# A two-layer decoder trunk on eight cores: the first loads and the orders of work are remade

**Profiler page.** The page is one execution under the profiler, slowest core; times in us unless marked ns, Lnnn a source line. Parts: engine busy times, 40 slices in busy tenths (PEclk is TensorE's granted clock), DMA queues, the critical chain, the costliest instruction groups (busy, mean ns, idle before and its releaser), DMA issues.

```text
span 4127.4 us, 65334 instructions; the slowest of 8 cores (4116.0 to 4127.4 us)
## 1 busy us (share of the span) xinstructions
PE 3994.8 (97%) x21150; PEld 1904.0 (46%) x21560; DVE 2605.8 (63%) x3147; ACT 1744.0 (42%) x3229; POOL 1004.5 (24%) x1411
## 2 busy tenths in 40 slices
...
GB/s 154 161 137 163 153 144 90 119 163 126 168 193 105 109 109 70 66 114 120 88 112 115 96 123 97 64 70 93 128 84 153 82 124 86 84 72 82 132 86 57
DMA packets 201022, 463.60 MB, mean 112 GB/s; under 512 B 105520, under 2 KB 121136, under 8 KB 177584
## 3 DMA queue, kind: packets, MB, share of 16 engines
...
...
HBM read 426.93 MB, written 95.62 MB: 127 GB/s over the span
## 4 chain that ended last, share of the span: by engine, by line
PE 93%; DVE 2%; DMA 2%; issue 2%; ACT 1%; another core or an unknown queue 0%; DVEq 0%; ACTq 0%; POOL 0%; SPq 0%; POOLq 0%
PE ps L896 59%; PE ps L1110 15%; PE ps L927 8%; PE ps L1091 5%; PE ps L949 2%; DMA xT<-xpT 1%; PE ps L939 1%; PE ps L1033 1%; PE ps L982 1%; DMA wr<-wpk 0%; DMA se<-smix 0%; DVE tw L1499 0%; ACT ar L1196 0%; PE ps L862 0%; PE ps L963 0%
## 5 line engine op out<-in xcount | busy, mean ns | idle before, releaser
L896 PE MATMUL ps<-xT,wr 128*128 128x512 bf16 (+1 forms) x12535 | 2591.8, 362 | 74.5 <-DMA wr<-wpk 19.7
L896 PEld LDWEIGHTS ps<-xT,wr 128*128 128x128 bf16 x12816 | 1193.9, 98 | 1405.8 <-issue 88.0
L1267 ACT ACTIVATE tw<-ps,prm 128x1024 f32<-128x1024 f32 (+1 forms) x460 | 462.5, 1005 | 605.1 <-PE ps L896 592.1
L1110 PE MATMUL ps<-ar 128*128 128x512 bf16 x2845 | 626.9, 379 | 6.5 <-DVE x_tok L1371 3.5
L1646 DVE SCALAR_TENSOR_TENSOR tw<-ps,prm,tw 128x1023 f32<-128x1023 f32 (+1 forms) x460 | 473.2, 1029 | 213.7 <-ACT fcl L1283 104.5
L1231 ACT ACTIVATE tb<-ps,prm 128x1024 bf16<-128x1024 f32 (+1 forms) x200 | 215.9, 1079 | 686.5 <-PE ps L896 669.7
L1648 DVE SCALAR_TENSOR_TENSOR tw<-ps,prm,tw 128x1022 f32<-128x1022 f32 (+1 forms) x460 | 474.2, 1031 | 48.0
L1767 POOL TENSOR_TENSOR ar<-tw 128x1024 bf16<-128x1024 f32 (+1 forms) x230 | 425.3, 1850 | 307.1 <-ACT tw L1298 257.5
L1712 POOL DMA_DIRECT2D wr<-wscr x198 | 110.7, 559 | 1591.8 <-PE ps L896 636.9
L1110 PEld LDWEIGHTS ps<-ar 128*128 128x128 bf16 x2904 | 283.6, 98 | 345.2 <-issue 4.0
L927 PE MATMUL ps<-ar,wr 128*128 128x512 bf16 (+1 forms) x1704 | 383.3, 363 | 7.1 <-ACT ar L1203 5.8
...
## 6 DMA issues: line engine op xcount, KB each, us to landing
wr<-wscr POOLq DMA_DIRECT2D x108, 1024.0 KB, 5.4
...
```

Source lines behind the costliest of these rows:

```text
L896: r = e.matmul(ps[:, b + h // 512, 0:m], lhsT=W[:, kc, c0:c0 + 128], rhs=self.xT[:, kc, t0 + h:t0 + h + m], start=(kc == 0), stop=(kc == 7))
L1110: r = e.matmul(ps[:, b + ch, :], lhsT=self.ar[:, 11 + jl, t * 128:(t + 1) * 128], rhs=self.ar[:, jl, ch * 512:(ch + 1) * 512], start=(jl = ...
L1267: e.activation(c, P, AF.Identity, bias=self.p_fcb(l, col), scale=self.p_fcw(l, 2, col)).then_inc(*sg("act_up").up(s))
```

**Starting point.**

| what | value |
|---|---|
| time, median of 3 runs | 4131.33 us |
| profiled execution, own time | 4129.27 us |
| its span | 4127.4 us |
| PE busy | 3994.8 us (97%) |
| DVE / ACT / POOL busy | 2605.8 / 1744.0 / 1004.5 us |
| chain that ended last | PE 93%, DVE 2%, DMA 2%, issue 2% |
| HBM read / written | 426.93 / 95.62 MB |

**Reference program.**

```python
h = x @ w_in                     # q 512, k 128, v 128, gu 512, gv 512, sb 512, sc 512, sh 512 columns
attn = swa_attend(q, k, v)       # window 128, 8 q heads, 2 kv heads, ALiBi bias, sinks
gm   = gu * (tril(gmlp_ws) @ layer_norm(gv) + gmlp_bs)      # chunks of 128 positions, 4 groups
scv  = sb * causal_dwconv(sc * sh, mixconv_w)
gates = sigmoid(x @ w_gate + b_gate)                        # three branches of 1024
merged = gates[0] * (attn @ p_attn) + gates[1] * (gm @ p_gmlp) + gates[2] * (scv @ p_conv)
x = layer_norm(ALPHA * x + merged @ w_o)
a, g = split(causal_dwconv(x @ w_up, ffn_conv_w) + ffn_conv_b)   # 2 x 2816 columns
x = layer_norm(ALPHA * x + (silu(g) * a) @ w_down)
```

**Change tried.**

- The first weight piece (q) is stored column block by column block and loaded in four transfers of 256 KB with a semaphore each; product `fm:q:c` waits for its own block alone.
- In the first group x's second half (B, 1 MB) is loaded as two quarters C (tokens 512 to 767) and D (768 to 1023) of 512 KB each, from a second copy of the input; q's and k's products for them are made for each quarter.
- SyncE's tables wait for D instead of for piece 0; the spatial weights and masks wait for table 1 also. The write-backs of pieces 0 and 1 wait for S of x.
- The fp32 spatial weights and masks land in rows of x_tok (6, 7, 8) instead of in ar; those rows of x are loaded after `wst`. The first scores no longer wait for `wst`.
- The PLAN strings of all groups are remade, in the order of steps and in the PSUM banks; of the 1157 steps of PLAN[0, 0] 940 keep their order against each other, of the 1222 of PLAN[0, 1] 1054, and in the plans of the later groups all but 4 to 10 steps do; there nearly all that differs is the numbers of the banks.

```diff
-SPAN = {"A": (0, 512), "B": (512, 512), "AB": (0, 1024), "S": (1024, 128)}
+SPAN = {"A": (0, 512), "B": (512, 512), "C": (512, 256), "D": (768, 256), "AB": (0, 1024), "S": (1024, 128)}
 PLAN[0, 0] = """
-xt:A wload:0 wload:1 xt:B xt:S wload:2 fm:q:0:A@0 wback:0 gprep fm:q:1:A@1 fe:q:0:A fm:q:2:A@0 fe:q:1:A wback:1
-fm:q:3:A@1 fe:q:2:A fm:k:0:A@0 fe:q:3:A kv:0@1 fe:k:0:A kv:1@2 kvd:0 kv:2@3 kvd:1 kv:3@4 kvd:2 as:0:1@6 kvd:3 as:1:0@0
-as:1:1@2 fm:q:0:B@5 fm:q:1:B@4 fe:q:0:B fm:q:2:B@5 fe:q:1:B fm:q:3:B@4 fe:q:2:B fm:k:0:B@5 fe:q:3:B fm:q:0:S@4
-fe:k:0:B fm:q:1:S@5 fe:q:0:S fm:q:2:S@4 fe:q:1:S fm:q:3:S@5 fe:q:2:S fm:k:0:S@4 wback:2 fe:q:3:S kv:4@5 fe:k:0:S
-kv:5@4 kvd:4 kv:6@5 kvd:5 kv:7@4 kvd:6 kv:8@5 kvd:7 wload:3 sck kvd:8 kve:8 fm:gu:0:AB@4 tabE fe:gu:0:AB fm:gu:0:S@4
+xt:A wload:0 wload:1 xt:C xt:D xt:S wload:2 fm:q:0:A@0 fm:q:1:A@1 fe:q:0:A fm:q:2:A@0 fe:q:1:A fm:q:3:A@1 fe:q:2:A
+fe:q:3:A fm:k:0:A@0 kv:0@1 fe:k:0:A kv:1@2 kvd:0 kv:2@3 kvd:1 fm:q:0:C@4 kvd:2 fm:q:1:C@5 fe:q:0:C fm:q:2:C@4 fe:q:1:C
+fm:q:3:C@5 fe:q:2:C fm:k:0:C@4 fe:q:3:C wback:0 fm:q:0:D@5 wback:1 fe:k:0:C fm:q:1:D@4 fe:q:0:D fm:q:2:D@5 fe:q:1:D
+fm:q:3:D@4 fe:q:2:D fm:k:0:D@5 fe:q:3:D fm:q:0:S@4 fe:k:0:D fm:q:1:S@6 fe:q:0:S fm:q:2:S@7 fe:q:1:S fm:q:3:S@0
+fe:q:2:S fm:k:0:S@1 wback:2 fe:q:3:S kv:3@2 fe:k:0:S kv:4@3 kvd:3 as:0:1@4 kv:5@2 kvd:4 kv:6@3 kvd:5 kv:7@6 kvd:6
+as:1:0@0 ax:0:1 kv:8@7 kvd:7 as:1:1@2 ax:1:0 kvd:8 fm:gu:0:AB@4 gprep ax:1:1 kve:8 tabE fm:gu:0:S@6 fm:gu:1:AB@0
+am:0:1 fe:gu:0:AB am:1:0 fe:gu:0:S pv:0@2 am:1:1 fe:gu:1:AB as:2:0@4 as:2:1@6 pn:0 wload:3 sck ax:2:0 pv:1@0
...
     def w_here(self, s):
 
+        if s[:4] == ("fm", 0, 0, "q"):
+            return [self.dm("q%d" % s[4]).at((0, 0, 0))]
         return [self.dm("wr%d" % (self.pos[(s[1], s[2], p)] % NSLOT)).at((s[1], s[2], p)) for p in self.piece_of(s)]
...
             elif k == "wback":
...
+                if s[1] == 0:
+                    for c in range(4):
+                        e.wait_ge(*dm("q%d" % c).at((0, 0, 0)))
+                else:
+                    e.wait_ge(*dm("wr%d" % slot).at((g, l, p)))
+                if s[1] < 2:
+                    e.wait_ge(*dm("xtS").at(("xt", 0, "S")))
...
-                if (g, l) == (0, 0):
-                    e.wait_ge(*sg("dve_wst").at(1))
...
+                    if n == 0:
+                        for c in range(4):
+                            e.dma_start(out=wr[:, c * 1024:c * 1024 + 1024], in_=self.wpk[l, p, :, c * 1024:c * 1024 + 1024]
+                                        ).then_inc(*dm("q%d" % c).up(pc))
...
-                e.wait_ge(*dm("wr0").at((0, 0, 0)))
+                e.wait_ge(*dm("xtD").at(("xt", 0, "D")))
                 for i in range(3):
                     e.dma_start(out=self.tw(i), in_=self.tabs[i]).then_inc(*dm("tab%d" % i).up(s))
+                e.wait_ge(*dm("tab1").at(s))
                 for i in range(2):
                     e.dma_start(out=self.wst_f[i], in_=self.gwsk[i].rearrange("p (n t) -> p n t", t=128)).then_inc(*dm("wstf").up("wst"))
...
                     e.wait_ge(*sg("pe_kv").at(("kv", 0, 0, 7)))
+                    if t > 5:
+                        e.wait_ge(*sg("dve_wst").at(1))
```

More of the change, by code:

```diff
@@ new lines @@
+wload:7 gm:7@1 atr:4@6 fe:sb:3:S as:7:0@4 atc:4 ax:7:0 fm:sc:0:AB@4 gvs:8 am:6:1 gmn:6 xload:0 xload:1 xload:2 xload:3
+xload:4 xload:5 xload:6 xload:7 xload:8 pn:5 gm:8@0 fe:sc:0:AB as:7:1@6 fm:sc:0:S@2 gmn:7 fm:sh:0:AB@4 ax:7:1 gmn:8
+fe:sc:0:S wback:7 am:7:0 am:7:1 fm:sh:0:S@3 fe:sh:0:AB pv:6@0 fm:sc:1:AB@6 fe:sh:0:S cv:0:AB atr:5@2 fe:sc:1:AB
+fm:sc:1:S@3 pv:7@4 fm:sh:1:AB@6 atc:5 fe:sc:1:S cv:0:S pn:6 fm:sh:1:S@2 atr:6@3 fe:sh:1:AB fm:sc:2:AB@0 atc:6 pn:7
+fe:sh:1:S cv:1:AB fm:sc:2:S@4 fe:sc:2:AB fm:sh:2:AB@6 fe:sc:2:S atr:7@5 fm:sh:2:S@4 cv:1:S atc:7 fm:sc:3:AB@2
@@ new lines @@
+fe:sh:2:AB fe:sh:2:S cv:2:AB fm:sc:3:S@0 fe:sc:3:AB fm:sh:3:AB@6 wload:8 fe:sc:3:S fm:sh:3:S@1 gate:0:0:AB@4 cv:2:S
+wload:9 fe:sh:3:AB wback:8 fe:sh:3:S mst br:0:0:AB@2 cv:3:AB gte:0:0:AB gate:0:0:S@0 br:0:0:S@1 gate:0:1:AB@6 wback:9
+cv:3:S br:0:1:AB@4 ucout gte:0:0:S kvcar sffl:0 brm:0:0:AB gte:0:1:AB sffl:1 lnload:0 gate:0:1:S@0 br:0:1:S@6
+gte:0:1:S brm:0:0:S gate:1:0:AB@2 brm:0:1:AB wload:10 brm:0:1:S br:1:0:AB@4 gte:1:0:AB gate:1:0:S@1 brm:1:0:AB
+br:1:0:S@0 gte:1:0:S gate:1:1:AB@6 brm:1:0:S wback:10 br:1:1:AB@2 gte:1:1:AB gate:1:1:S@4 brm:1:1:AB br:1:1:S@5
@@ new lines @@
+gte:1:1:S gate:2:0:AB@0 wload:11 brm:1:1:S br:2:0:AB@6 gte:2:0:AB gate:2:0:S@2 brm:2:0:AB br:2:0:S@3 gte:2:0:S
+gate:2:1:AB@4 wback:11 brm:2:0:S br:2:1:AB@0 gte:2:1:AB gate:2:1:S@6 brm:2:1:AB br:2:1:S@7 gte:2:1:S gate:0:2:AB@2
+wload:12 brm:2:1:S br:0:2:AB@4 gte:0:2:AB gate:0:2:S@0 brm:0:2:AB br:0:2:S@1 gte:0:2:S gate:0:3:AB@6 brm:0:2:S
+wback:12 br:0:3:AB@2 gte:0:3:AB gate:0:3:S@4 brm:0:3:AB br:0:3:S@5 gte:0:3:S gate:1:2:AB@0 wload:13 brm:0:3:S
+br:1:2:AB@6 gte:1:2:AB gate:1:2:S@2 brm:1:2:AB br:1:2:S@3 gte:1:2:S gate:1:3:AB@4 wback:13 brm:1:2:S br:1:3:AB@0
@@ new lines @@
+gte:1:3:AB gate:1:3:S@6 brm:1:3:AB br:1:3:S@7 gte:1:3:S gate:2:2:AB@2 wload:14 brm:1:3:S br:2:2:AB@4 gte:2:2:AB
+gate:2:2:S@0 brm:2:2:AB br:2:2:S@1 gte:2:2:S gate:2:3:AB@6 wback:14 brm:2:2:S br:2:3:AB@2 gte:2:3:AB gate:2:3:S@4
+brm:2:3:AB br:2:3:S@5 gte:2:3:S gate:0:4:AB@0 wload:15 brm:2:3:S br:0:4:AB@6 gte:0:4:AB gate:0:4:S@2 brm:0:4:AB
+br:0:4:S@3 gte:0:4:S gate:0:5:AB@4 brm:0:4:S wback:15 br:0:5:AB@0 gte:0:5:AB gate:0:5:S@6 brm:0:5:AB br:0:5:S@7
+gte:0:5:S gate:1:4:AB@2 wload:16 brm:0:5:S br:1:4:AB@4 gte:1:4:AB gate:1:4:S@0 se:0 brm:1:4:AB br:1:4:S@1 gte:1:4:S
@@ new lines @@
+gate:1:5:AB@6 sffl:2 wback:16 brm:1:4:S br:1:5:AB@2 gte:1:5:AB gate:1:5:S@4 brm:1:5:AB br:1:5:S@5 gte:1:5:S
+gate:2:4:AB@0 wload:17 brm:1:5:S br:2:4:AB@6 gte:2:4:AB gate:2:4:S@2 brm:2:4:AB br:2:4:S@3 gte:2:4:S gate:2:5:AB@4
+wback:17 brm:2:4:S br:2:5:AB@0 gte:2:5:AB gate:2:5:S@6 brm:2:5:AB br:2:5:S@7 gte:2:5:S gate:0:6:AB@2 wload:18
+brm:2:5:S br:0:6:AB@4 gte:0:6:AB gate:0:6:S@0 brm:0:6:AB br:0:6:S@1 gte:0:6:S gate:0:7:AB@6 brm:0:6:S wback:18
+br:0:7:AB@2 gte:0:7:AB gate:0:7:S@4 brm:0:7:AB br:0:7:S@5 gte:0:7:S gate:1:6:AB@0 wload:19 brm:0:7:S br:1:6:AB@6
@@ new lines @@
+cy:0:g:B silu:0:B cy:1:a:B upt:1:g:B up:0:a:S@4 silu:1:A prod:0:B up:0:g:S@0 upe:2:a:AB up:2:g:AB@2 cy:1:g:B se:1
+upe:0:a:S upt:2:a:AB upe:0:g:S prod:1:A sffl:3 silu:1:B up:1:a:S@1 upe:2:g:AB prod:1:B up:1:g:S@5 up:3:a:AB@6
+upt:0:a:S cy:0:a:S upt:0:g:S upe:1:a:S wload:24 upt:2:g:AB cy:0:g:S upe:1:g:S fsts:0 silu:0:S prod:0:S xsc:0:0
+up:2:a:S@4 up:2:g:S@0 upe:3:a:AB xadd:0:0 upt:1:a:S up:3:g:AB@2 upt:1:g:S upe:2:a:S upt:3:a:AB cy:1:a:S upe:2:g:S
+cy:1:g:S silu:1:S prod:1:S silu:2:AB up:4:a:AB@6 upt:2:a:S prod:2:AB upe:3:g:AB upt:2:g:S upt:3:g:AB xsc:0:1 cy:2:a:S
@@ new lines @@
+wload:26 fsts:2 up:7:a:AB@0 prod:5:AB upe:6:g:AB upt:5:a:S upt:5:g:S upt:6:g:AB xsc:0:4 cy:5:a:S cy:5:g:S xadd:0:4
+silu:5:S up:6:a:S@4 upe:7:a:AB up:6:g:S@5 up:7:g:AB@2 upe:6:a:S upt:7:a:AB prod:5:S upe:6:g:S silu:6:AB up:8:a:AB@6
+prod:6:AB upe:7:g:AB upt:6:a:S upt:6:g:S upt:7:g:AB xsc:0:5 cy:6:a:S cy:6:g:S xadd:0:5 silu:6:S up:7:a:S@0 wback:25
+upe:8:a:AB up:7:g:S@1 up:8:g:AB@4 upe:7:a:S upt:8:a:AB prod:6:S se:4 upe:7:g:S silu:7:AB sffl:6 wload:27 fsts:3
+up:9:a:A@2 prod:7:AB upe:8:g:AB upt:7:a:S upt:7:g:S up:8:a:S@3 upt:8:g:AB xsc:0:6 up:9:g:A@6 cy:7:a:S cy:7:g:S
@@ new lines @@
+upt:10:a:S prod:10:A upe:10:g:S upt:9:g:B cy:10:a:S fsts:5 upe:10:a:B lnload:1 dn:0:1:0@2 cy:9:g:B upt:10:g:S
+upe:10:g:B cy:10:g:S upt:10:a:B silu:10:S prod:10:S silu:9:B upt:10:g:B cy:10:a:B wdb:0 wback:27 wback:28 prod:9:B
+dn:0:0:1 dn:0:1:1 cy:10:g:B dnr:0:0:1 se:6 dn:0:2:2@6 silu:10:B dnr:0:1:1 sffl:8 prod:10:B wback:29 dn:0:3:2@0
+dnr:0:2:2 dn:0:4:2@4 dnr:0:3:2 dn:0:5:2@2 dnr:0:4:2 dn:0:6:2@6 dnr:0:5:2 dn:0:7:2@0 dnr:0:6:2 dn:0:8:2@4 dnr:0:7:2
+up:11:a:AB@2 wd:1 dnr:0:8:2 up:11:g:AB@6 upe:11:a:AB upt:11:a:AB up:12:a:AB@0 upe:11:g:AB upt:11:g:AB up:11:a:S@4
@@ new lines @@
+upe:20:a:A upt:19:g:AB up:20:g:A@2 cy:18:a:S cy:18:g:S se:11 silu:18:S upe:19:a:S up:19:g:S@3 prod:18:S up:21:a:A@6
+upe:20:g:A upt:20:a:A silu:19:AB up:20:a:S@7 upt:19:a:S up:21:g:A@4 prod:19:AB upe:19:g:S upt:20:g:A upe:21:a:A
+up:20:g:S@5 up:20:a:B@0 upt:19:g:S upe:20:a:S cy:19:a:S upt:21:a:A cy:19:g:S upe:21:g:A up:21:a:S@1 up:20:g:B@2
+silu:19:S upt:20:a:S prod:19:S silu:20:A cy:20:a:S upt:21:g:A upe:20:g:S prod:20:A up:21:g:S@3 fsts:10 upe:20:a:B
+up:21:a:B@6 upt:20:g:S wload:34 upe:21:a:S cy:20:g:S upt:20:a:B silu:20:S up:21:g:B@7 prod:20:S silu:21:A prod:21:A
@@ new lines @@
+sck kv:0@0 fe:k:0:S kv:1@1 kvd:0 kv:2@2 kvd:1 kv:3@3 kvd:2 kv:4@6 kvd:3 as:0:1@4 kvd:4 kv:5@7 ax:0:1 kv:6@6 kvd:5
+as:1:0@0 kvd:6 kv:7@7 ax:1:0 am:0:1 as:1:1@2 kv:8@6 kvd:7 ax:1:1 am:1:0 fm:gu:0:AB@4 wload:4 kvd:8 kve:8 am:1:1
+wback:3 fm:gu:0:S@0 fe:gu:0:AB pv:0@2 ucin gv:0@1 pn:0 fe:gu:0:S ucin_s as:2:0@6 gvb:0 as:2:1@4 ax:2:0 fm:gu:1:AB@2
+am:2:0 gvr:0 ax:2:1 gvn:0 pv:1@0 am:2:1 fe:gu:1:AB fm:gu:1:S@6 pn:1 atr:0@7 gv:1@4 fe:gu:1:S atc:0 as:3:0@2 gvb:1
```

(81 more changed lines are left out.)

632 lines of the change are left out of this document (253 added, 379 removed).

**Forecast.** The prediction took TensorE to bound the kernel, with its gaps at the start being waits for data. Gains of 7 + 7 + 4 + 4 = 22 us took 4131 to 4109 us, range 4094 to 4130 us.

**After the run.** New time over old: 1.0021, so close to no change.

| | before | after |
|---|---|---|
| median of 15 runs of each | 4131.08 us | 4140.02 us |
| profiled execution, own time | 4129.27 us | 4132.93 us |
| its span, slowest core | 4127.4 us | 4131.1 us |

The ratio is 1.0021 with a 95% interval of [1.0012, 1.0030]: the changed kernel is slower by about 0.2%, some 9 us. Ratios and intervals here are of undisturbed runs alone; in a disturbed run the cores of one die ran at a lower clock, whatever the kernel, and that can move a plain median a good deal.

The account below looks back on a forecast made before the run.

Parts of the forecast that it names:

- First product at 12.3 us, 7 us gained: Kernel start: needing 1.25 MB instead of 2 MB before TensorE's first product moves it from 19.7 to about 12.3 us.
- Wait for x's second half from 10.7 to about 3 us: Start, after x's first half: the next quarter of x lands at 29 us without competing transfers, some 7 us gained.
- Small gaps and tables, 8 us in all: Start: about 4 us from the gap before the products from 62 to 68 us, 4 of VectorE's 8.3 us table wait.
- The gv products, the gated MLP's values, begin 22 us earlier: End of the start: the gv products, which began at 98.97 us, should begin some 22 us earlier.
- All of it is on TensorE's path, since TensorE stays full afterwards: Behind the gv products: TensorE stays busy, so the whole 22 us gain reaches the kernel's time.
- The rival, remade orders that bring waits into full stretches: First group: 17.5 us more idling in each of three 500 us stretches adds some 52 us, about 4161; no separate chance.

**Why the prediction was wrong.**

I predicted 4109 us; 4140.02 were measured, and the time went the other way.

- **First product at 12.3 us, 7 us gained.** The data came later than in proportion to the bytes: TensorE starts at 15.6 us where it was 20.4 (medians of the cores), 4.8 us gained.
- **Wait for x's second half from 10.7 to about 3 us.** It is gone: no wait from 16.6 to 42 us on the profiled core. This step gave more than I forecast.
- **Small gaps and tables, 8 us in all.** The wait for VectorE's attention product went from 6.1 to 4.0 us (medians), and the small gaps gave some 4 us.
- **The gv products, the gated MLP's values, begin 22 us earlier.** In the median of the cores they began at 70.2 in place of 93.6 us, and TensorE's waits ahead of them fell from 43.0 to 21.6 us, 21.4 us less. (On the slowest core of each profile it was 99.0 to 69.8 us.) The sum up to here was nearly right, partly by luck: the first product gave 4.8 us for the 7 forecast, x's second half 10.8 for 7, the attention product 2.1 for 4.
- **"All of it is on TensorE's path, since TensorE stays full afterwards."** This is the step that failed. Behind the gv products TensorE did not stay full. The gate bias, the LayerNorm rows and the convolution state, which VectorE needs for the next stage, had not landed. They are issued at 54 to 56 us (bias and LayerNorm rows at 23 to 25 us before, the state at 69) and land at 87 to 94 us, where they landed at 48 to 53 us and the state at 85, as they share the engines with the large weight loads. TensorE waits a median of 19.0 us for the spatial product, the first that hangs on them. Over the first 100 us its waits sum to a median of 40.9 us, where they were 42.9. The waits moved; hardly any went away. Issuing the small loads right behind the ALiBi tables left the wait at 20.0 us; holding one 1 MB weight load back until 68 to 70 us brought it to 2.9 to 8.1 us on five cores of eight (on three it stayed at 22 to 23 us, for a reason that is open) and the kernel to 0.9989 [0.9975, 1.0004] of the time before. The Trainium skill, "DMA: Bandwidth & Descriptors", section "Issuing engines are not separate DMA queues", says that transfers started by SyncE, ScalarE and GpSimd end up on the same 16 engines and interleave; the trace agrees, since 64 KB issued at 55.7 us took 38.1 us to land among weight loads of 1 MB.
- **What the long gap costs beside itself.** After it TensorE runs at the lower clock: eight matmuls take 3.57 us at 101 us, where eight take 1.90 us at 116 us, the granted clock of 99 to 106 us is 0.53, and over the first 150 us the granted clock is 0.88 to 0.91 on the cores, where it was 0.92 to 0.94. Of 23 us of lead 5.2 are left at the first spatial product, and 3.1 at 578 us (medians of the cores). The kernel before with new plans only behind this point, whose beginning is the same, shows 1.8 us at this place, so the lead can hardly be told from the spread between executions.
- **The rival, remade orders that bring waits into full stretches.** I named it and priced it at 52 us if each of the first group's three stretches of 500 us idled by 17.5 us more. What happened is smaller and is one step. **The main cause of the slower kernel is the write-back of weight piece 35, which the remade plan sets ahead of the layer norm's statistics at the end of the first group's layer 0.** ScalarE takes its steps in order and stands 12.3 us until the piece has landed; the layer norm waits, TensorE idles 4.7 us (median), and the granted clock from 590 to 625 us is 0.90 in place of 1.00. From 3.1 us ahead at 578 us the kernel falls to 6.3 us behind at 649 us. With this one step put back alone, everything else as changed, TensorE idles at most 0.4 us there, the kernel is 0.7 us ahead at 649 us, and the ratio to the kernel before went from 1.0021 [1.0012, 1.0030] to 1.0002 [0.9991, 1.0014].

So the miss of 31 us has two parts: some 19 us of the forecast gain (22 forecast, 3.1 left at 578 us) went back at the wait for the small loads and the low clock behind it, and some 9 us were lost at the write-back. With the write-back put back there is neither gain nor loss: 2.2 us of lead at 578 us, 0.1 us behind at 810 us, 1.7 us behind at the end (medians of the cores). Where this small lead goes is not shown. The remade plans behind the first group's layer 0 are a candidate: with them alone behind the old beginning, common instructions went from 1.8 us early at 578 us to 3.8 us late at 810 us, but the kernel measured 1.0001 [0.9976, 1.0026], too wide an interval to say.
